# Low weights written over the raw weights, in one ring of seven buffers that TensorE's unit count releases

## The chip, the cores and the metric

The kernel runs on the 8 cores of one Trainium2 chip, the same program on each with its own rows of the sequence. The metric is the device time of the slowest core in microseconds.

## What is computed

A trunk of two layers over 1024 rows of width 1024 in fp32. Layer 0 has a gMLP mixer and a SwiGLU FFN, layer 1 sliding-window attention (chunks of 64, window 128, 16 query heads, 2 key/value heads, learned sinks) and a SwiGLU FFN of width 2816. Cut to what matters:

```python
for layer in range(DEPTH):
    if layer == N_A_LAYERS:
        k_band, v_band = shared_kv(h, kv_norm, w_kv, cos, sin)
    hn = rms_norm(h, norm_mix_pre[layer])
    mix = gmlp_mixer(hn, ...) if layer < N_A_LAYERS else swa_sink_mixer(hn, k_band, v_band, ...)
    h = h + rms_norm(mix, norm_mix_post[layer])
    ff = swiglu(rms_norm(h, norm_ffn_pre[layer]), f_w_gate_up[layer], f_w_down[layer])
    h = h + rms_norm(ff, norm_ffn_post[layer])
```

Each core holds 128 rows of its own ("own") and 64 rows before them ("halo"), which layer 0 computes as well; layer 1 needs the own rows alone.

## The kernel before

**Weights in units.** Every weight matrix is cut into units of 128 x 2048 fp32, 1 MiB, 99 in all and loaded in the order of use (`weights[i]`): gMLP value units 0 to 7, gate units 8 to 15, output units 16 to 23, first FFN gate-up 24 to 45 and down 46 to 56, key/value 57, query 58 to 61, attention output 62 to 65, second FFN gate-up 66 to 87 and down 88 to 98. The names `U_G0`, `U_D0`, `U_KV`, `U_Q`, `U_O`, `U_G1` and `U_D1` are the first units of these groups, and `U_MORE` is 63.

**A product in three passes.** To keep fp32 accuracy on fp32r matmuls, a unit passes through three engines. SP issues its load into a tile `raw` (`load_unit`, L400). ScalarE rounds it to a high half `WH` (`hi`, L915) and counts `w_hi`. VectorE subtracts, `WL = raw - WH` (`lo`, L1166), and counts `w_lo`. TensorE multiplies high x high and low x high with WH and then high x low with WL (`own_pass` L537, `halo_pass` L544); after the last low pass it counts `unit_done`. A unit is 12 matmuls of 512 columns for own rows, and 8 more for the halo in layer 0.

**Buffers.** There are 4 tiles each of raw (`NR`), WH and WL (`NW`), 8 KiB per partition each. Units 4 to 6 go into three further raw tiles laid over `HS` (`NR_FIRST`), which is free then. From unit 63 on, two more raw tiles (`NR_MORE`) lie over halo scratch that layer 1 doesn't use. `raw_plan` computes for each unit its tile, its use number and the unit that had the tile before. Load i waits on `w_lo` until VectorE has subtracted that former unit: four places back up to unit 62, six places back after it. High half i waits until TensorE has ended unit i - 4.

**What sets the order.** Each engine's program is written out by hand, and each runs in order. SP has one queue, so a wait of one load holds those behind it. Among the loads stand the loads of norm gains (`gain`), which wait for `x_ready`, `v_normed` or `y_gain`, and units 63 and 64 wait for `proj_free`. ScalarE and VectorE call `hi` and `lo` four units ahead of TensorE, between the activations, norms and splits of the stage. In the gate-up stages one turn c is two units: TensorE runs `slab_own` (or `slab`) on both and then `hidden_transposes` of the turn before (L652), which wait for VectorE's product `u_own` (L1383); on VectorE that product stands behind `lo` of unit 2c + 4. After each sub-layer a norm (`norm`, `new_own`) stands between the last unit and the next group, and on VectorE the low halves of the next group's units 1 to 3 come after the norm's own work: `lo(U_G1 + 1)`, unit 67, is the first low half after the norm that precedes the second FFN.

Of the kernel before, what the change touches and what calls it, by code (L numbers as in the profile page):

```python
# [19 lines left out]
F32R = mybir.dt.float32r  # L20
ACT = mybir.ActivationFunctionType
# [3 lines left out]
P = 128  # L25
# [21 lines left out]
UNIT = UK * BANK  # L47
# [13 lines left out]
U_G1 = U_O + 4  # L61
U_D1 = U_G1 + 2 * N_G
UNITS = U_D1 + N_DOWN
NR = 4
NW = 4

U_MORE = U_O + 1
NR_MORE = 2
NR_FIRST = 3
# [47 lines left out]
def raw_plan():  # L117

    ring, wide = list(range(NR)), [NR + r for r in range(NR_MORE)] + list(range(NR))
    plan, uses, last = [], {}, {}  # L120
    for i in range(UNITS):
        if i < NR:
            r = i
        elif i < NR + NR_FIRST:
            r = NR + NR_MORE + i - NR
        elif i < U_MORE:
            r = ring[(i - NR - NR_FIRST) % NR]
        else:
            r = wide[(i - U_MORE) % (NR + NR_MORE)]
        uses[r] = uses.get(r, 0) + 1  # L130
        plan.append((r, uses[r], last.get(r)))
        last[r] = i
    return plan


assert (U_MORE - NR - NR_FIRST) % NR == 0
RAW = raw_plan()


# [12 lines left out]
def build_trunk(nc, x_own, x_halo, weights, gains, b_twice, b_below, b_sign, ln_gb, ws_own, ws_halo, bs_own, bs_halo,  # L152
                rope_own, rope_halo, mask, sinks, out):
    KB = 1024
    place = {"at": -(-nc.sbuf_base // 64) * 64}

    def sb(name, shape, dtype=F32, at=None):
        size = int(np.prod(shape[1:])) * 4
        if at is None:
            at = place["at"]  # L160
            place["at"] = -(-(at + size) // 64) * 64
        return nc.alloc_sbuf_tensor_at(name, list(shape), dtype, offset=at)

    here = lambda: place["at"]

    raw = [sb(f"raw{r}", [P, UNIT]) for r in range(NR)]
    WH = [sb(f"WH{r}", [P, UNIT], F32R) for r in range(NW)]
    WL = [sb(f"WL{r}", [P, UNIT], F32R) for r in range(NW)]

    XS = sb("XS", [P, KT, 2 * TOK], F32R)  # L170
    at_hs = here()
# [27 lines left out]
    at_t = here()  # L199
# [8 lines left out]
    assert at_b == at_t + 12 * KB  # L208
    raw += [sb(f"raw{NR + r}", [P, UNIT], at=at_t + 4 * KB + r * 4 * UNIT) for r in range(NR_MORE)]
    raw += raw_first  # L210
    place["at"] = at_b + 8 * KB
    kv_halo = sb("kv_halo", [P, 2 * P], at=at_b)
    ka = sb("ka", [P, P], at=at_b + KB)
# [59 lines left out]
    w_hi, w_lo, unit_done = sem("w_hi"), sem("w_lo"), sem("unit_done")  # L273
# [34 lines left out]
    def f(ap):  # L308
        return ap.bitcast(F32)
# [23 lines left out]
    def own_part(x, ks, part):  # L333
        return x[:, ks, x.shape[2] - P:] if part else x[:, ks, 0:P]
# [38 lines left out]
    with nc.Block() as block:  # L373

        @block.sync
        def _(sp):
            def gain(dst, g, signal):
                sp.dma_start(dst[:, :], gains[g]).then_inc(signal, 16)

            def load_ln(s):  # L380

                if s >= 2:
                    sp.wait_ge(v_normed, s - 1)
                sp.dma_start(ln[s % 2][:, :, :], ln_gb[s]).then_inc(ln_loaded[s % 2], 16)

            def load_unit(i):
                r, _, before = RAW[i]
                if U_MORE <= i < U_MORE + NR_MORE:

                    sp.wait_ge(proj_free, S_KV + 1)  # L390
                else:

                    if before is not None:
                        sp.wait_ge(w_lo, before + 1)
                if i == 0:

                    sp.dma_start(raw[0][:, 0:UNIT // 2], weights[0, :, 0:UNIT // 2]).then_inc(first_loaded, 16)
                    sp.dma_start(raw[0][:, UNIT // 2:], weights[0, :, UNIT // 2:]).then_inc(loaded[0], 16)
                    return
                sp.dma_start(raw[r][:, :], weights[i]).then_inc(loaded[r], 16)  # L400

            def load_spatial():

                sp.wait_ge(x_tr, 3)
                sp.dma_start(ws_st[:, :, :], ws_own).then_inc(ws_loaded, 16)
                sp.dma_start(ws_st_h[:, :, :, :], ws_halo).then_inc(ws_loaded, 16)
                sp.dma_start(bs_o[:, :], bs_own).then_inc(bs_loaded, 16)
                sp.dma_start(bs_h[:, :], bs_halo).then_inc(bs_loaded, 16)

            def load_attention():  # L410
                sp.dma_start(rope_o[:, :, :], rope_own).then_inc(attn_loaded, 16)
                sp.dma_start(rope_h[CHUNK:P, :, :], rope_halo).then_inc(attn_loaded, 16)
                for g in range(NKV):
                    sp.dma_start(mask_t[g * HEAD:g * HEAD + 1, :], mask).then_inc(attn_loaded, 16)
                sp.dma_start(sink[:, :, :].rearrange("p a b -> p (a b)"), sinks.to_broadcast([P, 16])).then_inc(attn_loaded, 16)

            sp.dma_start(g_pre[0:1, :], gains[0, 0:1]).then_inc(g_row_loaded, 16)
            sp.dma_start(h_own[:, :], x_own).then_inc(x_loaded["o"], 16)
            sp.dma_start(h_halo[:, :], x_halo).then_inc(x_loaded["h"], 16)
            for i in range(UNITS):  # L420
                if i == 4:

                    sp.wait_ge(b_ready, N_V)
                    load_bias(sp, 1)
                if i == 7:
                    load_spatial()
                if i == 8:
                    load_ln(0)
                    load_ln(1)
                if i == 13:  # L430
                    load_attention()
                if i in (15, 18):
                    load_ln(i // 3 - 3)
                if i == 22:

                    sp.wait_ge(x_ready, X_BEFORE[1, "h"])
                    gain(g_pre, 1, g_pre_loaded)
                    sp.wait_ge(v_normed, N_V)
                    gain(g_post, 5, g_post_loaded)
                if i == U_G0 + 10:  # L440

                    sp.wait_ge(x_ready, X_BEFORE[2, "h"])
                    gain(g_pre, 2, g_pre_loaded)
                    gain(g_post, 6, g_post_loaded)
                    gain(g_q, 3, g_q_loaded)
                if i == U_G1:

                    sp.wait_ge(x_ready, X_BEFORE[3, "o"])
                    gain(g_pre, 4, g_pre_loaded)
                    gain(g_post, 7, g_post_loaded)  # L450
                if i == U_G1 + 10:

                    sp.wait_ge(y_gain, Y_BEFORE[4, "o"])
                    gain(g_post, 8, g_post_loaded)
                load_unit(i)
            for e, o in enumerate(own_halves(4)):
                sp.wait_ge(h_new, Y_BEFORE[4, "o"] + e + 1)
                sp.dma_start(out[:, half_of(o)], xn_own[:, half_of(o)]).then_inc(stored, 16)
            sp.wait_ge(stored, 32)
# [72 lines left out]
        def _(pe):  # L532


            def own_pass(x, part, w, u, tiles, width, first=None, last=None):
                for slot, k, dst in tiles:
                    mm = nc.tensor.matmul(dst, own_part(x, k, part), w[u % NW][:, slot * width:(slot + 1) * width],  # L537
                                          start=k == first, stop=k == last)
                return mm

            def halo_pass(w, u, tiles, width, first=None, last=None):

                for slot, k, dst, x in tiles:
                    mm = nc.tensor.matmul(dst, x[:, k, P:2 * P], w[u % NW][:, slot * width:(slot + 1) * width],  # L544
                                          start=k == first, stop=k == last)
                return mm

# [357 lines left out]
        def _(act):  # L905
            def hi(i):

                if i >= UNITS:
                    return
                r, uses, _ = RAW[i]  # L910
                act.wait_ge(loaded[r], 16 * uses)
                if i >= NW:

                    act.wait_ge(unit_done, i - NW + 1)
                nc.scalar.activation(WH[i % NW][:, :], raw[r][:, :], ACT.Copy).then_inc(w_hi, 1)  # L915

            def square_h(n, t, es=range(2)):
                if t == "h":
# [89 lines left out]
            for c in range(N_V + N_U):  # L1008
                hi(2 * c + NW)
                shift_halo(c, c, 2 * c)  # L1010
                gelu_own(c)
                if c == 1:
                    split_bias(1)
                if c == S_U + 2:

                    act.wait_ge(w_lo, NR + NR_FIRST)
                if c >= S_U + 2:
                    hidden_hi(c - S_U - 2)
                hi(2 * c + 1 + NW)
                gelu_halo(c)  # L1020
# [139 lines left out]
        def _(dve):  # L1160
            def lo(i):

                if i >= UNITS:
                    return
                dve.wait_ge(w_hi, i + 1)
                nc.vector.tensor_tensor(WL[i % NW][:, :], raw[RAW[i][0]][:, :], f(WH[i % NW][:, :]), ALU.subtract).then_inc(w_lo, 1)  # L1166

            G_PRE = {1: 16, 2: 32, 3: 48}

# [438 lines left out]
```

## Time and profile before

| What | Value |
|---|---|
| Median of 3 runs | 471.58 us (471.51 to 471.75) |
| The profiled execution | 472.7 us |
| Span of its slowest core, core 3 | 470.8 us (cores: 466.1 to 470.8) |
| Busy: TensorE matmul, VectorE, ScalarE, GpSimd | 447.6, 344.9, 277.2, 34.4 us |
| Moved by DMA | 112.43 MB, 239 GB/s on average |
| High halves (L915), low halves (L1166) | 98 of 1914 ns, 98 of 2287 ns |

The slowest core's first to last instruction is the span; the execution's own time has 1.9 us more around it. A busy matmul engine isn't one at its peak, since the ends of matmuls are modelled, so the pace of units is taken from starts. In the list of units, the first is loaded and split in two pieces, hence 98 whole ones. In timelines a row merges instructions that follow each other, with the start of the first and the length to the end of the last.

### The profile page before, as it was taken

The numbers are of one execution on the slowest core, as the hardware profiler recorded it, in microseconds if no ns is written. First come the engines' busy times: TensorE is split into PE (matmuls) and PEld (weight loads), VectorE is DVE, ScalarE is ACT, GpSimd is POOL, SyncE is SP. The second block draws the span as 40 slices with busy tenths as digits, with TensorE's granted clock in tenths as the row PEclk, the third lists the DMA queues.
The fourth block names the chain that finished last, engine by engine and source line by source line (L and its number), as shares of the span: only waits on it lengthen the run. The fifth ranks groups of instructions, "written<-read, shape, count | busy, mean of one in ns | idle before, by whom it ended". The sixth has DMA issues, their size and how long they took to land.

```text
span 470.8 us, 5428 instructions; the slowest of 8 cores (466.1 to 470.8 us)
## 1 busy us (share of the span) xinstructions
PE 447.6 (95%) x2120; PEld 355.8 (76%) x2120; DVE 344.9 (73%) x339; ACT 277.2 (59%) x310; POOL 34.4 (7%) x54
## 2 busy tenths in 40 slices
PE   8699999999999999999999999988899999898994
PEld 7488886776888787888888888877567778676873
DVE  4866879876447869576767564569997898788775
ACT  3966565434326757656564634374677965777662
POOL 4004010000002330000000000121001000000000
PEclk9899999999999999999999999989999999999999
DMA  7999739856261399986646665422899499999971
GB/s 210 328 307 338 244 125 275 285 190 213 110 235 42 117 322 275 336 311 220 243 180 219 237 244 205 168 89 90 262 326 346 152 307 306 347 345 347 342 270 45
DMA packets 17516, 112.43 MB, mean 239 GB/s; under 512 B 2499, under 2 KB 2499, under 8 KB 4942
## 3 DMA queue, kind: packets, MB, share of 16 engines
q1 hardware_dynamic: 17474, 112.05, 70.1%
q8 instruction: 17, 0.28, 0.2%
q14 instruction: 9, 0.07, 0.1%
q10 hardware_dynamic: 16, 0.03, 0.0%
HBM read 111.55 MB, written 0.52 MB: 238 GB/s over the span
## 4 chain that ended last, share of the span: by engine, by line
PE 64%; DMA 14%; DVE 12%; ACT 5%; issue 2%; POOL 1%; DVEq 0%; ACTq 0%; POOLq 0%
PE ps L537 33%; PE ps L544 22%; DMA raw<-weights 12%; DVE WL L1166 7%; ACT WH L915 3%; DMA b_low<-b_below 2%; PE ps L666 1%; PE ps L667 1%; PE ps L652 1%; PE ps L665 1%; PE ps L654 1%; PE ps L637 1%; ACT prob L1115 1%; DVE b_sum L1243 1%; DVE XS L1197 1%
## 5 line engine op out<-in xcount | busy, mean ns | idle before, releaser
L1166 DVE TENSOR_TENSOR WL<-raw,WH 128x2048 fp32r<-128x2048 f32 x98 | 223.4, 2287 | 70.9 <-ACT WH L915 69.9
L915 ACT ACTIVATE WH<-raw 128x2048 fp32r<-128x2048 f32 x98 | 187.0, 1914 | 88.1 <-PE ps L537 54.0
L537 PE MATMUL ps<-WH,XS 128*128 128x512 f32 (+1 forms) x496 | 123.6, 390 | 4.2 <-ACT XS L958 2.9
L537 PEld LDWEIGHTS ps<-WH,XS 128*128 128x128 f32 x496 | 91.4, 188 | 23.5 <-ACT WH L1000 2.7
L537 PE MATMUL ps<-WL,XS 128*128 128x512 f32 (+1 forms) x248 | 66.1, 388 | 0.1
L537 PE MATMUL ps<-WH,HS 128*128 128x512 f32 x240 | 59.8, 391 | 0.1
L537 PEld LDWEIGHTS ps<-WL,XS 128*128 128x128 f32 x248 | 46.4, 189 | 9.9 <-DVE WL L1166 0.5
L537 PEld LDWEIGHTS ps<-WH,HS 128*128 128x128 f32 x240 | 44.7, 188 | 9.8 <-issue 0.5
L544 PE MATMUL ps<-WH,XS 128*128 128x512 f32 (+1 forms) x160 | 44.7, 403 | 0.5 <-DVE XS L1197 0.5
L544 PE MATMUL ps<-WL,XS 128*128 128x512 f32 (+1 forms) x160 | 43.2, 394 | 0.0
L544 PEld LDWEIGHTS ps<-WL,XS 128*128 128x128 f32 x160 | 30.6, 197 | 6.2 <-DVE WL L1166 0.2
L544 PEld LDWEIGHTS ps<-WH,XS 128*128 128x128 f32 x160 | 29.4, 195 | 7.6 <-DVE XS L1197 1.6
L970 ACT ACTIVATE shift<-ps 64x512 f32<-64x512 f32 x19 | 11.3, 595 | 39.3 <-PE ps L537 39.2
L537 PE MATMUL ps<-WL,HS 128*128 128x512 f32 x120 | 32.5, 392 | 0.2 <-DVE WL L1166 0.2
L537 PEld LDWEIGHTS ps<-WL,HS 128*128 128x128 f32 x120 | 22.3, 188 | 5.4 <-DVE WL L1166 0.8
L544 PE MATMUL ps<-WH,HS 128*128 128x512 f32 x76 | 21.0, 398 | 0.0
L544 PE MATMUL ps<-WL,HS 128*128 128x512 f32 x76 | 20.4, 390 | 0.0
L652 PE MATMUL ps<-ident,u_own 128*128 128x128 f32 x60 | 13.5, 275 | 4.2 <-DVE u_own L1383 3.6
L544 PEld LDWEIGHTS ps<-WL,HS 128*128 128x128 f32 x76 | 14.3, 188 | 3.1
L544 PEld LDWEIGHTS ps<-WH,HS 128*128 128x128 f32 x76 | 13.8, 188 | 3.7 <-issue 0.8
L485 POOL TENSOR_SCALAR y_ms_h<-y_ssq_h 64x1 f32<-64x1 f32 x2 | 0.4, 183 | 209.5 <-ACT xn_halo L938 209.5
L695 PE MATMUL ps<-ident 128*128 128x128 f32 x104 | 14.2, 296 | 1.6 <-POOL ident L466 1.6
(172 smaller groups left out, 410.9 us busy)
## 6 DMA issues: line engine op xcount, KB each, us to landing
raw<-weights SPq DMA_DIRECT2D x98, 1024.0 KB, 8.3
ln<-ln_gb SPq DMA_DIRECT2D x4, 512.0 KB, 12.5
g_post<-gains SPq DMA_DIRECT2D x4, 512.0 KB, 10.4
g_pre<-gains SPq DMA_DIRECT2D x3, 512.0 KB, 9.8
raw<-weights SPq DMA_DIRECT2D x2, 512.0 KB, 9.3
h_own<-x_own SPq DMA_DIRECT2D x1, 512.0 KB, 4.1
g_q<-gains SPq DMA_DIRECT2D x1, 512.0 KB, 11.6
y<-xn_own SPq DMA_DIRECT2D x2, 256.0 KB, 2.1
```

Of the source, the lines that this page charges most:

```text
L537: mm = nc.tensor.matmul(dst, own_part(x, k, part), w[u % NW][:, slot * width:(slot + 1) * width], start=k == first, stop=k == last)
L544: mm = nc.tensor.matmul(dst, x[:, k, P:2 * P], w[u % NW][:, slot * width:(slot + 1) * width], start=k == first, stop=k == last)
L637: mm = nc.tensor.transpose(view[:, i, :], src[0:r, k * P:(k + 1) * P], ident[0:r, 0:r])
L652: mm = nc.tensor.transpose(dst[:, 0:P], u_own[r][:, i * P:(i + 1) * P], ident[:, :])
L654: mm = nc.tensor.transpose(dst[:, P:2 * P], u_pad[r][:, i * P:(i + 1) * P], ident[:, :])
L665: nc.tensor.matmul(ps[:, MIX, c], ws_oo[:, g, :], v_own[:, w], start=True, stop=False)
L666: nc.tensor.matmul(ps[:, MIX, c], ws_h[:, g, 0:P], v_halo[:, w], start=False, stop=True)
L667: mm = nc.tensor.matmul(ps[0:HALO, MIX + 1, c], ws_h[:, g, P:P + CHUNK], v_halo[:, w], start=True, stop=True)
L695: nc.tensor.transpose(ps[:, bank, 0:P], ident[:, :], ident[:, :])
L915: nc.scalar.activation(WH[i % NW][:, :], raw[r][:, :], ACT.Copy).then_inc(w_hi, 1)
L970: nc.scalar.activation(shift[e % 2][:, :], ps[HALO:P, 2 + j % 2, :], ACT.Copy).then_inc(shifted, 1)
L1166: nc.vector.tensor_tensor(WL[i % NW][:, :], raw[RAW[i][0]][:, :], f(WH[i % NW][:, :]), ALU.subtract).then_inc(w_lo, 1)
```

## The change

The tile WL goes: VectorE writes the low half over the raw weights, and TensorE reads it there. The space makes seven raw tiles instead of four (`NR`) and five high halves instead of four (`WB`). Since the low half now lives in the raw tile, load i waits on `unit_done`, for TensorE's end of the unit that had the tile before. That is seven places back from unit 17 to 62. Units 0 to 9 have fresh tiles (7 to 9 are now those over HS), and 10 to 16 follow units 0 to 6, ten places back. From unit 65 on there are nine tiles and the wait is nine places back; 63 and 64 still wait for `proj_free`. High half i waits for unit i - 5. `NW` stays 4 and still says how far ahead `hi` and `lo` are called, so the order of the calls on every engine is the same.

```diff
--- before.py
+++ after.py
@@ -61,8 +61,9 @@
 U_G1 = U_O + 4
 U_D1 = U_G1 + 2 * N_G
 UNITS = U_D1 + N_DOWN
-NR = 4
+NR = 7
 NW = 4
+WB = 5
 
 U_MORE = U_O + 1
 NR_MORE = 2
@@ -117,6 +118,8 @@
 def raw_plan():
 
     ring, wide = list(range(NR)), [NR + r for r in range(NR_MORE)] + list(range(NR))
+    turn = (U_MORE - NR - NR_FIRST) % NR
+    wide = wide[:NR_MORE] + ring[turn:] + ring[:turn]
     plan, uses, last = [], {}, {}
     for i in range(UNITS):
         if i < NR:
@@ -133,7 +136,6 @@
     return plan
 
 
-assert (U_MORE - NR - NR_FIRST) % NR == 0
 RAW = raw_plan()
 
 
@@ -163,9 +165,9 @@
 
     here = lambda: place["at"]
 
+    at_raw = here()
     raw = [sb(f"raw{r}", [P, UNIT]) for r in range(NR)]
-    WH = [sb(f"WH{r}", [P, UNIT], F32R) for r in range(NW)]
-    WL = [sb(f"WL{r}", [P, UNIT], F32R) for r in range(NW)]
+    WH = [sb(f"WH{r}", [P, UNIT], F32R) for r in range(WB)]
 
     XS = sb("XS", [P, KT, 2 * TOK], F32R)
     at_hs = here()
@@ -208,6 +210,10 @@
     assert at_b == at_t + 12 * KB
     raw += [sb(f"raw{NR + r}", [P, UNIT], at=at_t + 4 * KB + r * 4 * UNIT) for r in range(NR_MORE)]
     raw += raw_first
+
+    WL = [sb(f"WL{r}", [P, UNIT], F32R, at=at) for r, at in enumerate(
+        [at_raw + r * 4 * UNIT for r in range(NR)] + [at_t + 4 * KB + r * 4 * UNIT for r in range(NR_MORE)] +
+        [at_hs + r * 4 * UNIT for r in range(NR_FIRST)])]
     place["at"] = at_b + 8 * KB
     kv_halo = sb("kv_halo", [P, 2 * P], at=at_b)
     ka = sb("ka", [P, P], at=at_b + KB)
@@ -391,7 +397,7 @@
                 else:
 
                     if before is not None:
-                        sp.wait_ge(w_lo, before + 1)
+                        sp.wait_ge(unit_done, before + 1)
                 if i == 0:
 
                     sp.dma_start(raw[0][:, 0:UNIT // 2], weights[0, :, 0:UNIT // 2]).then_inc(first_loaded, 16)
@@ -532,16 +538,19 @@
         def _(pe):
 
 
+            def half_weights(w, u):
+                return WH[u % WB] if w is WH else WL[RAW[u][0]]
+
             def own_pass(x, part, w, u, tiles, width, first=None, last=None):
                 for slot, k, dst in tiles:
-                    mm = nc.tensor.matmul(dst, own_part(x, k, part), w[u % NW][:, slot * width:(slot + 1) * width],
+                    mm = nc.tensor.matmul(dst, own_part(x, k, part), half_weights(w, u)[:, slot * width:(slot + 1) * width],
                                           start=k == first, stop=k == last)
                 return mm
 
             def halo_pass(w, u, tiles, width, first=None, last=None):
 
                 for slot, k, dst, x in tiles:
-                    mm = nc.tensor.matmul(dst, x[:, k, P:2 * P], w[u % NW][:, slot * width:(slot + 1) * width],
+                    mm = nc.tensor.matmul(dst, x[:, k, P:2 * P], half_weights(w, u)[:, slot * width:(slot + 1) * width],
                                           start=k == first, stop=k == last)
                 return mm
 
@@ -909,10 +918,10 @@
                     return
                 r, uses, _ = RAW[i]
                 act.wait_ge(loaded[r], 16 * uses)
-                if i >= NW:
-
-                    act.wait_ge(unit_done, i - NW + 1)
-                nc.scalar.activation(WH[i % NW][:, :], raw[r][:, :], ACT.Copy).then_inc(w_hi, 1)
+                if i >= WB:
+
+                    act.wait_ge(unit_done, i - WB + 1)
+                nc.scalar.activation(WH[i % WB][:, :], raw[r][:, :], ACT.Copy).then_inc(w_hi, 1)
 
             def square_h(n, t, es=range(2)):
                 if t == "h":
@@ -1013,7 +1022,7 @@
                     split_bias(1)
                 if c == S_U + 2:
 
-                    act.wait_ge(w_lo, NR + NR_FIRST)
+                    act.wait_ge(unit_done, NR + NR_FIRST)
                 if c >= S_U + 2:
                     hidden_hi(c - S_U - 2)
                 hi(2 * c + 1 + NW)
@@ -1163,7 +1172,7 @@
                 if i >= UNITS:
                     return
                 dve.wait_ge(w_hi, i + 1)
-                nc.vector.tensor_tensor(WL[i % NW][:, :], raw[RAW[i][0]][:, :], f(WH[i % NW][:, :]), ALU.subtract).then_inc(w_lo, 1)
+                nc.vector.tensor_tensor(WL[RAW[i][0]][:, :], raw[RAW[i][0]][:, :], f(WH[i % WB][:, :]), ALU.subtract).then_inc(w_lo, 1)
 
             G_PRE = {1: 16, 2: 32, 3: 48}
```

**SP's queue from load 62 on, before.** `raw_49` to `raw_52` are raw tiles 0 to 3, `raw_96` and `raw_97` the two extra tiles; the rows are loads 62 to 71 with two gains between 65 and 66.

```order
L400 DMA raw_52<-weights 128x2048 [waits w_lo]
L400 DMA raw_96<-weights 128x2048 [waits proj_free]
L400 DMA raw_97<-weights 128x2048 [waits proj_free]
L400 DMA raw_49<-weights 128x2048 [waits w_lo]
L378 DMA g_pre<-gains 128x1024 [waits x_ready]
L378 DMA g_post<-gains 128x1024
L400 DMA raw_50<-weights 128x2048 [waits w_lo]
L400 DMA raw_51<-weights 128x2048 [waits w_lo]
L400 DMA raw_52<-weights 128x2048 [waits w_lo]
L400 DMA raw_96<-weights 128x2048 [waits w_lo]
L400 DMA raw_97<-weights 128x2048 [waits w_lo]
L400 DMA raw_49<-weights 128x2048 [waits w_lo]
```

**The same place now.** `raw_49` to `raw_55` are raw tiles 0 to 6.

```order
L406 DMA raw_52<-weights 128x2048 [waits unit_done]
L406 DMA raw_96<-weights 128x2048 [waits proj_free]
L406 DMA raw_97<-weights 128x2048 [waits proj_free]
L406 DMA raw_53<-weights 128x2048 [waits unit_done]
L384 DMA g_pre<-gains 128x1024 [waits x_ready]
L384 DMA g_post<-gains 128x1024
L406 DMA raw_54<-weights 128x2048 [waits unit_done]
L406 DMA raw_55<-weights 128x2048 [waits unit_done]
L406 DMA raw_49<-weights 128x2048 [waits unit_done]
L406 DMA raw_50<-weights 128x2048 [waits unit_done]
L406 DMA raw_51<-weights 128x2048 [waits unit_done]
L406 DMA raw_52<-weights 128x2048 [waits unit_done]
```

No load has moved against the others. What each waits for has: the count of low halves has become the count of ended units, for 66 to 71 of units 57 to 62 (before: of low halves 60 to 65), and 65 waits for unit 56.

**SP's queue at the start, from load 7 to 11, before.** `raw_64` to `raw_66` are the tiles over HS.

```order
L408 DMA bs_h<-bs_halo 64x8
L400 DMA raw_49<-weights 128x2048 [waits w_lo]
L384 DMA ln_110<-ln_gb 128x1024
L384 DMA ln_111<-ln_gb 128x1024
L400 DMA raw_50<-weights 128x2048 [waits w_lo]
L400 DMA raw_51<-weights 128x2048 [waits w_lo]
L400 DMA raw_52<-weights 128x2048 [waits w_lo]
L400 DMA raw_49<-weights 128x2048 [waits w_lo]
```

**The same place now.**

```order
L414 DMA bs_h<-bs_halo 64x8
L406 DMA raw_64<-weights 128x2048
L390 DMA ln_122<-ln_gb 128x1024
L390 DMA ln_123<-ln_gb 128x1024
L406 DMA raw_65<-weights 128x2048
L406 DMA raw_66<-weights 128x2048
L406 DMA raw_49<-weights 128x2048 [waits unit_done]
L406 DMA raw_50<-weights 128x2048 [waits unit_done]
```

Loads 7 to 9 have lost their wait, and 10 and 11 wait for TensorE's end of units 0 and 1 instead of low halves 3 and 7.

## Rows read from the trace of the kernel before

**Rows 1.** The cores: span, mean granted TensorE clock.

```profile
core 3: 470.8 us, clock 0.991
...
core 5: 468.7 us, clock 0.991
```

**Rows 2.** Windows of core 3: busy us by engine, clock, DMA share, GB/s.

```profile
260.00:270.00 10.00, 10.00 (x47) 8.28 (x46) 6.03 (x7) 5.97 (x5) 0.00 (x0) 1.00 0.63 221
...
380.00:390.00 10.00, 10.00 (x48) 8.20 (x47) 10.00 (x9) 6.45 (x6) 0.00 (x0) 1.00 0.98 295
390.00:400.00 10.00, 10.00 (x47) 8.22 (x46) 7.66 (x6) 5.90 (x7) 0.00 (x0) 1.00 1.00 313
...
410.00:420.00 10.00, 9.69 (x44) 7.74 (x43) 8.68 (x7) 7.77 (x8) 0.00 (x0) 1.00 1.00 343
```

**Rows 3.** Timeline of ScalarE, core 3: start, length, instruction, idle before it.

```profile
403.76 1.92 ACT L915 ACTIVATE WH<-raw 128x2048 fp32r<-128x2048 f32 x1 [0.53 <-DMA raw<-weights]
...
459.26 1.92 ACT L915 ACTIVATE WH<-raw 128x2048 fp32r<-128x2048 f32 x1 [0.55 <-DMA raw<-weights]
```

**Rows 4.** Timeline of TensorE, core 3: low passes of units 64 and 65.

```profile
357.24 1.07 PE L537 MATMUL ps<-WL,OS 128*128 128x512 f32 x4
...
359.96 1.08 PE L537 MATMUL ps<-WL,OS 128*128 128x512 f32 x4
```

**Rows 5.** Timeline of TensorE, core 3, second FFN: transposes, and the last unit.

```profile
378.22 0.41 PE L652 MATMUL ps<-ident,u_own 128*128 128x128 f32 x2 [0.45 <-DVE u_own L1383]
...
383.97 0.38 PE L652 MATMUL ps<-ident,u_own 128*128 128x128 f32 x2
...
401.06 0.38 PE L652 MATMUL ps<-ident,u_own 128*128 128x128 f32 x2
...
408.55 0.41 PE L652 MATMUL ps<-ident,u_own 128*128 128x128 f32 x2 [1.64 <-DVE u_own L1383]
...
439.14 0.38 PE L652 MATMUL ps<-ident,u_own 128*128 128x128 f32 x2
...
462.13 1.99 PE L537 MATMUL ps<-WH,HS 128*128 128x512 f32 x8
```

**Rows 6.** Timeline of SP's queue, core 3: loads 72 and 73.

```profile
360.39 11.04 SPq L400 DMA_DIRECT2D raw<-weights  x2
```

**Rows 7.** DMA, core 3: 40 slices of 328 to 470 us; issues; load 73's.

```profile
GB/s 88 314 288 302 286 353 337 337 372 323 309 5 39 415 293 305 298 300 312 298 332 369 335 346 330 355 348 344 351 337 358 318 358 342 330 358 74 0 0 148
...
raw<-weights SPq DMA_DIRECT2D x36, 1024.0 KB, 14.3
...
raw<-weights SPq DMA_DIRECT2D x1, 1024.0 KB, 5.8
```

**Rows 8.** Timeline of TensorE, core 5: the same transposes, and the last unit.

```profile
384.09 0.38 PE L652 MATMUL ps<-ident,u_own 128*128 128x128 f32 x2
...
460.04 1.98 PE L537 MATMUL ps<-WH,HS 128*128 128x512 f32 x8
```

**Rows 9.** Timeline of core 3: loads 59 and 60, unit 53's end, high halves 59, 60.

```profile
291.32 4.86 SPq L400 DMA_DIRECT2D raw<-weights  x2
...
300.39 1.07 PE L537 MATMUL ps<-WL,HS 128*128 128x512 f32 x4
...
312.10 3.71 ACT L915 ACTIVATE WH<-raw 128x2048 fp32r<-128x2048 f32 x2
```

**Rows 10.** Groups of VectorE by shape: busy us, mean ns, idle before.

```profile
L1166 DVE TENSOR_TENSOR WL<-raw,WH 128x2048 fp32r<-128x2048 f32 x98 | 223.4, 2287 | 70.9 <-ACT WH L915 69.9 <-POOL h_rstd_o L493 0.9
L1383 DVE SCALAR_TENSOR_TENSOR u_own<-ps,h_rstd_o,u_own 128x256 f32<-128x256 f32 x22 | 10.4, 473 | 2.4 <-ACT u_own L1068 2.4
L1231 DVE TENSOR_TENSOR HS<-ps,HS 128x256 fp32r<-128x256 f32 x22 | 9.0, 410 | 0.0
...
L1209 DVE TENSOR_TENSOR t_halo<-t_halo,g_post 64x1024 f32<-64x1024 f32 x2 | 2.5, 1237 | 2.6 <-ACT xn_halo L938 2.6
...
L1192 DVE TENSOR_TENSOR xn_halo<-h_halo,g_pre 64x1024 f32<-64x1024 f32 x1 | 1.2, 1218 | 0.1
```

## Prediction

> **What bounds the kernel now.** I read the cores first, then the windows, then TensorE's timeline and what its gaps wait for. The profiled execution took 472.7 us; its slowest core, core 3, spans 470.8 us, core 5 468.7 us [rows 1]. TensorE is busy nearly throughout, so only its gaps, and the time hidden in long units, can be won. The windows show where loads matter. In layer 0's FFN the DMA engines are busy 0.63 of the time and TensorE is full; from 380 us on the DMA share is 0.98 to 1.00 and TensorE falls below 10 in 10 [rows 2]. There ScalarE starts each high half the moment its load lands: unit 80's at 403.76 us, unit 98's (the last) at 459.26 us [rows 3]. So the second FFN is paced by the stream of loads.
>
> What that costs is read on TensorE. A pair of gate-up units with its transposes takes 5.70 us when nothing is late (from 383.97 to 401.06 us are three pairs); a unit without transposes takes 2.72 us, as between the two low passes of [rows 4]. Against this pace [rows 5]: 401.06 to 408.55 us is one pair, 1.79 us too long; 408.55 to 439.14 us is five pairs, 2.09 us too long; 439.14 to 462.13 us is one pair and six units, 5.70 + 16.32 us, and 0.97 us too long. Sum 4.85, so **4.9 us**. The gap of 1.64 us at 408.55 us is the same wait: the transposes wait for VectorE's u_own, which stands behind unit 80's low half, and 403.76 + 1.92 + 2.29 + 0.47 = 408.4 us. The 0.45 us at 378.22 us is not of this kind: there VectorE is catching up after the norm, with all data landed.
>
> **Loads of the second FFN.** Load 73 is the last piece of an SP row that starts at 360.39 us and runs 11.04 us, so it was issued at about 371.1 us [rows 6]: it waited for low half 67, which comes after the norm. Meanwhile the DMA engines ran dry: in slices of 3.55 us from 328 us, the eleventh to thirteenth (363.5 to 374.2 us) moved 309, 5 and 39 GB/s, where 345 is usual later (the first row of [rows 7]). That is (36 + 340 + 306) x 3.55 = 2.4 MB, or 2.3 loads of 1.05 MB. In the changed kernel load 73 waits for TensorE's end of unit 64, load 74 for unit 65 and load 75 for unit 66, the first after the norm. Units 64 and 65 end at 358.3 and 361.0 us (starts plus lengths of [rows 4]). So load 73 is queued 12.8 us earlier, load 74 right behind it, before the queue empties, and the hole is filled. From load 73's old landing, 376.9 us (371.1 plus the 5.8 us in the last row of [rows 7]), to 459.24 us there are 25.5 loads (one half-size gain among them), 3.23 us each. So the hole is worth 2.3 x 3.23 = 7.5 us by bytes; I take **7 us**. Load 62, which goes out before the norm of layer 0 has ended instead of after it, helps the loads behind it by at most part of one load more, and isn't counted. The last load would then land at 452.2 us.
>
> TensorE needs less. At its own pace unit 98 starts at 462.13 - 4.9 = 457.2 us, and its low half, ready 1.92 + 2.29 us after landing and wanted 1.8 us into the unit, asks for a landing by 454.8 us. That is 4.4 us ahead of the old 459.2 us, and the shift offers 7. At unit 80 the data was 1.8 us late, also under 7. After that TensorE, not the DMA engines, paces the stage, and the 4.9 us on core 3 are all won. Later in the stage a load is issued nine units ahead, 9 x 2.72 = 24.5 us at least, while a load in the full queue takes about 14 us to land (the second row of [rows 7]), so the issue doesn't bind again.
>
> **The other cores.** Core 5 starts the stage latest: from its transposes at 384.09 to its last unit at 460.04 us are 75.95 us, against 462.13 - 383.97 - 4.85 = 73.3 us at full pace [rows 8]. It wins 2.7 us and ends at 466.0 us; core 3 ends at 465.9 us. The slowest core goes from 470.8 to 466.0 us: **4.8 us**.
>
> **Loads elsewhere.** Through layer 0 release by TensorE seven units back comes within about 1 us of release by VectorE four back. After the norm of layer 0 it is much earlier (28 to 33); across norm boundaries it is later: load 60 is the second of the two in the row at 291.32 us, so it was issued by 296.2 us, and now waits for unit 53, whose low pass ends at 301.5 us. ScalarE wants it as the second of two at 312.10 us, at 314.0 us, so even at 12 us to land it costs nothing [rows 9]. At the start loads 7 to 9 wait for nothing and 10 to 16 for the unit ten back: all earlier or equal, under TensorE's full queue. The SP waits for x_ready, v_normed and y_gain stand where they were, and the last loads before them are no later than the waits. Price: 0.
>
> **The fifth high buffer.** It lets every other high half start one unit earlier. TensorE waits for none of them where they were held by it. Price 0, between 0 and the 0.45 us at 378.22 us, which VectorE's catch-up sets and I don't count.
>
> **Writing in place.** 99 low halves are written over their input. The trace has none in this shape. The nearest rows: t_halo over itself takes 1237 ns, xn_halo from two others 1218 ns at the same 64x1024 [rows 10]. That is 19 ns more for half the length, so from 0 to 0.04 us for each of 2287 ns. Where VectorE is behind (four low halves after the norm) that is at most 0.16 us. I take 0. Elsewhere a pair costs VectorE 2 x 2.29 + 0.47 + 0.41 = 5.46 us of 5.69 us [rows 10]: only 0.23 us of cover in the second FFN. The Trainium skill ("VectorE: DVE Perf Modes", mode 2x_2P) warns that an output over its own input changes behaviour where two elements are handled per cycle, and adds that fp32 tensor_tensor can't enter that mode. By that the in-place price would be zero too, and the slower rival below loses weight.
>
> **Sum.** 472.7 - 4.8 = 467.9 us on the profiled execution's own time. The median of the runs, 471.58 us, lies 1.1 us below that execution. If the 1.1 us is everywhere, the new median is 466.8 us; if it is load waits that the change removes anyway, 467.9 us. I take the middle, **467.3 us**.
>
> **Rivals.**
> *A. The rate, not the hole, is the limit.* With the hole filled, all cores stream without a pause from 329 us on. For: between 380 and 400 us, at a share near 1.00, the core moved only 295 and 313 GB/s against 343 later [rows 2]. If all 25.5 loads from 369.9 us (load 73's new landing) go at their mean, 304 GB/s or 3.45 us each, the last lands at 457.9 us, 1.3 us earlier than now. The time is then 470.3 us; at 295 GB/s nothing is won. Against: from 410 us on, with all cores streaming, the rate is 343 and more. The Trainium skill ("HBM Reference", Specifications) gives two cores that share a domain about 358 GB/s each. By that figure, as an estimate, 25.5 loads take 75 us and end near 445 us, so the whole 4.9 us would stand with more to spare; the rates between 380 and 400 us fall short of it, and the measurement decides.
>
> *B. It doesn't do what it says.* Seven buffers released by TensorE hold a unit longer than four released by VectorE, and both give about the same issue times. For: the first FFN. Against: load 73. Time 471.6 us.
>
> *C. Slower: VectorE becomes the bound.* The mechanism is the in-place write in the second FFN, with its cover of 0.23 us for two subtractions. If each took 0.35 us more (15%), four low halves after the norm cost 1.4 us, 14 pairs (0.70 - 0.23) each cost 6.6 us, and three places in the norms and attention some 1 us. That is 9.0 us, less the 4.9 us of load waits: 471.6 + 4.1 = 475.7 us. It decides from about 0.25 us per subtraction. Against: the nearest rows allow 0.04.
>
> **Numbers.** About 0.2% (0.9 us) is what a measurement can tell from no change. Forecast 0.66; A 0.17 (0.10 of it still over 0.2% faster, 0.07 not); B 0.04; C 0.13, in which I count whatever else would make VectorE or the later releases bind. Faster 0.76, same 0.11, slower 0.13. The range goes down to 466.0 us, which adds the 0.8 us of catch-up and rounding to the lower sum, and up to 470.9 us, which takes in A's time and leaves out C and some of the ties.
>
> **What would show it.** Right: load 73 issued near 358 us, no slice near 0 GB/s between 360 and 374 us, ScalarE's waits for loads gone until late, low halves still at 2.29 us, the pair at 5.69 us from 384 us to the end, TensorE's last unit starting near 457 us. Wrong: low halves over 2.4 us (C), a stage still tied to landings (A), or issue times as before (B).

## The result, and the profile after

The median is 467.82 us (467.32 to 467.98, 4 runs) against 471.60 us before, a ratio of 0.9918 (95% interval 0.9901 to 0.9935): 3.8 us or 0.8% faster. The forecast was 467.3 us.

In what follows, executions in which some cores were granted a mean TensorE clock of 0.96 or less are left out (their slowest cores span 474 us and more, whatever the kernel here); where a kernel has no other, the text says so.

The cores after, as in [rows 1]:

```profile
core 1: 465.5 us, clock 0.990
...
core 5: 465.4 us, clock 0.990
```

Core 1 is the slowest now, with core 5 just behind; both had been above 468 us. (Core 3 has 463.9 us at a clock of 0.997, so core 1 is the fairer one to read.) SP's queue where loads 73 to 75 go out, the first of them at 357.87 us (start, length, instructions), as in [rows 6]:

```profile
357.87 11.29 SPq L406 DMA_DIRECT2D raw<-weights  x3
369.21 0.43 SPq L384 DMA_DIRECT2D g_post<-gains  x1
```

The DMA engines in 40 slices of 328 to 470 us, and the time from issue to landing, as in [rows 7]:

```profile
GB/s 106 318 316 298 309 330 342 342 337 323 353 348 366 322 293 358 325 325 321 367 351 342 337 353 344 355 335 332 351 330 346 369 330 224 12 0 0 0 148 0
...
raw<-weights SPq DMA_DIRECT2D x36, 1024.0 KB, 12.7
```

The hole is gone: the eleventh to thirteenth slices moved 353, 348 and 366 GB/s where they had moved 309, 5 and 39. The windows of core 1, as in [rows 2] for core 3:

```profile
260.00:270.00 10.00, 10.00 (x47) 8.28 (x46) 8.81 (x10) 7.30 (x8) 0.00 (x0) 1.00 0.58 210
...
380.00:390.00 10.00, 10.00 (x48) 8.21 (x47) 10.00 (x9) 7.17 (x8) 0.00 (x0) 1.00 1.00 338
390.00:400.00 10.00, 10.00 (x47) 8.22 (x46) 10.00 (x9) 8.11 (x7) 0.00 (x0) 1.00 0.99 333
...
410.00:420.00 10.00, 10.00 (x48) 8.20 (x47) 9.51 (x8) 7.33 (x8) 0.00 (x0) 1.00 1.00 350
440.00:450.00 10.00, 10.00 (x46) 8.29 (x45) 6.70 (x4) 5.75 (x3) 0.00 (x0) 1.00 0.75 261
```

The DMA engines are still full, but TensorE is full too, 10.00 in each of these windows, and by 450 us the loads are over. ScalarE's high halves show how far ahead the data runs (start, length, instruction, idle before it), as in [rows 3]:

```profile
429.89 3.72 ACT L924 ACTIVATE WH<-raw 128x2048 fp32r<-128x2048 f32 x2
...
434.87 1.92 ACT L924 ACTIVATE WH<-raw 128x2048 fp32r<-128x2048 f32 x1 [1.25 <-DMA raw<-weights]
...
450.06 1.92 ACT L924 ACTIVATE WH<-raw 128x2048 fp32r<-128x2048 f32 x1 [0.57 <-DMA raw<-weights]
```

ScalarE meets its first late load only at 434.87 us (unit 93), and the last one, unit 98, is there at 450.06 us. TensorE in the second FFN, as in [rows 5] (L661 are the transposes that were L652):

```profile
377.76 0.41 PE L661 MATMUL ps<-ident,u_own 128*128 128x128 f32 x2 [0.45 <-DVE u_own L1392]
383.48 0.38 PE L661 MATMUL ps<-ident,u_own 128*128 128x128 f32 x2
...
400.59 0.38 PE L661 MATMUL ps<-ident,u_own 128*128 128x128 f32 x2
...
434.75 0.38 PE L661 MATMUL ps<-ident,u_own 128*128 128x128 f32 x2
...
456.76 1.98 PE L546 MATMUL ps<-WH,HS 128*128 128x512 f32 x8
```

From 400.59 to 434.75 us are six pairs, 5.69 us each: full pace to the end. From 383.48 us to the last unit are 73.28 us. The prediction's full pace was 73.3 us. The catch-up gap of 0.45 us after the norm stands as before. And the subtraction in place (group by shape: busy us, mean ns), as in [rows 10]:

```profile
L1175 DVE TENSOR_TENSOR WL<-raw,WH 128x2048 fp32r<-128x2048 f32 x98 | 222.1, 2285 | 39.8 <-ACT WH L924 38.7 <-POOL h_rstd_o L499 0.9
```

The mean is 2285 ns, against 2287 before.

### The profile page after: what moved, and what is told of

Same layout as the page of the kernel before. It is cut to its first block, busy times and chain, and to the rows that moved or that the text cites. A ratio compares the mean times of both kernels' runs of the same rounds, so it can differ in the third digit from the quotient of the medians.

```text
span 465.5 us, 5427 instructions; the slowest of 8 cores (462.1 to 465.5 us)
## 1 busy us (share of the span) xinstructions
PE 446.2 (96%) x2120; PEld 356.3 (77%) x2120; DVE 343.2 (74%) x339; ACT 274.2 (59%) x310; POOL 35.1 (8%) x54
## 4 chain that ended last, share of the span: by engine, by line
PE 81%; DVE 9%; ACT 4%; DMA 2%; issue 2%; POOL 1%; DVEq 0%; ACTq 0%; POOLq 0%
PE ps L546 50%; PE ps L553 22%; DVE WL L1175 3%; ACT WH L924 2%; DMA b_low<-b_below 2%; PE ps L661 1%; PE ps L675 1%; PE ps L676 1%; PE ps L674 1%; PE ps L663 1%; PE ps L646 1%; ACT xn_own L956 1%; ACT prob L1124 1%; DVE b_sum L1252 1%; DVE h_own L1234 0%
## 5 line engine op out<-in xcount | busy, mean ns | idle before, releaser
L1175 DVE TENSOR_TENSOR WL<-raw,WH 128x2048 fp32r<-128x2048 f32 x98 | 222.1, 2285 | 39.8 <-ACT WH L924 38.7
L924 ACT ACTIVATE WH<-raw 128x2048 fp32r<-128x2048 f32 x98 | 185.3, 1912 | 23.9 <-PE ps L546 15.9
L972 ACT ACTIVATE HS<-ps 128x384 fp32r<-128x384 f32 (+2 forms) x26 | 12.7, 489 | 11.6 <-PE ps L663 11.1
L1390 DVE TENSOR_TENSOR u_halo<-ps,shift 64x512 f32<-64x512 f32 x11 | 7.5, 681 | 15.9 <-ACT shift L979 15.9
L1077 ACT ACTIVATE u_own<-ps,h_rstd_o 128x256 f32<-128x256 f32 x22 | 10.5, 476 | 13.5 <-PE ps L546 13.2
```

The lines of the kernel that those rows point to most:

```text
L924: nc.scalar.activation(WH[i % WB][:, :], raw[r][:, :], ACT.Copy).then_inc(w_hi, 1)
L972: nc.scalar.activation(hid_hs(e, slice(0, tok)), view[..., 0:tok], ACT.Copy).then_inc(hs_hi, 1)
L1077: nc.scalar.activation(u_own[c % 2][:, 0:256], ps[:, j % 2, 0:256], ACT.Silu, scale=h_rstd["o"][:, 0:1]).then_inc(act_own, 1)
L1175: nc.vector.tensor_tensor(WL[RAW[i][0]][:, :], raw[RAW[i][0]][:, :], f(WH[i % WB][:, :]), ALU.subtract).then_inc(w_lo, 1)
L1390: nc.vector.tensor_tensor(u_halo[r][:, :], ps[0:HALO, 2 + b, :], shift[(S_G0 + c) % 2][:, :], ALU.add).then_inc(ffn_added, 1)
```

## The experiments

The theory: before, the DMA engines ran dry for some 7 us at the norm ahead of the second FFN, since load 73 waited for low half 67, and the stream never made that up; with the hole filled, TensorE paces the stage. The rivals: the fifth high half, the release by TensorE or the in-place scheme as such, the depth as such, and a stage that is tied to the stream whatever is filled.

**Hold load 73 alone.**

```diff
+                if i == U_G1 + 7:
+                    sp.wait_ge(w_lo, U_G1 + 2)
```

> The changed kernel, with one wait more: load 73 also waits until low half 67, the first after the norm, is done, as it did before. Loads 74 on wait for what is left of their own rules. Theory (the hole): load 73 goes out near 370.6 us, the DMA engines run dry from 367 to 373 us, the last load lands at 457 to 459 us, and nearly the whole gain is lost: 470.5 to 471.6 us. Rival (fifth high buffer, or loads elsewhere): the time stays at 467.8 us within 0.5.

It was run twice, the second time for an interval.

> The changed kernel with load 73 held until low half 67 is done, a second time for an interval. Theory (the hole): 470.5 to 471.6 us. Rival: 467.8 us.

The first gave 471.29 us, its one execution that counts; the second a ratio to the kernel before of 0.9993 (0.9980 to 1.0005). (Its mean, 471.9 us, is 0.3 us above the expected range, on a chip where the kernel before has 472.2 us.) One wait on one load of 99 takes back the whole gain. The DMA slices of the second run (328 to 470 us) and SP's queue:

```profile
GB/s 28 337 272 312 298 318 351 358 332 309 339 12 35 351 256 293 337 300 351 339 316 365 344 335 321 344 372 346 325 337 362 323 344 348 337 404 60 0 0 148
```

```profile
371.16 1.27 SPq L408 DMA_DIRECT2D raw<-weights  x3
```

The hole is back in the same two slices, 12 and 35 GB/s, and loads 73, 74 and 75 leave together at 371.16 us. In-place writing, seven tiles and five high halves are all still there.

**Four high halves instead of five.**

```diff
-WB = 5
+WB = 4
```

> The changed kernel with four high halves instead of five (high half i waits for unit i - 4 again); seven raw tiles and the low halves in place stay. Theory (the hole): 467.4 to 468.3 us. Rival (fifth high buffer): 469 us or more.

The first run has no execution that counts; in its profile the four cores with a clock of 0.99 span 465.0 to 465.8 us, as the changed kernel's do. So it was run again.

> The changed kernel with four high halves, a second time, since the first has no undisturbed time. Theory (the fifth high buffer is worth nothing here): 467.4 to 468.3 us. Rival: 469 us or more.

The second gave 467.53, 467.98 and 468.06 us, ratio 0.9903 (0.9876 to 0.9930). The fifth high half is worth nothing that can be measured in this order of calls. On the slowest core of each, ScalarE's waits for TensorE (us in total, times, longest) are 65.7 us with four and 15.9 us with five, and neither is in TensorE's way:

```profile
ACT WH L924 <- PE ps L546: 65.7, 40, 6.5
```

**Fewer raw tiles.** `NR = 5` and `NR = 6` instead of 7.

> The changed kernel with a ring of five raw tiles (seven in the second FFN): load 73 waits for unit 66, the first after the norm, that is until about 369 us, load 72 for unit 65. Theory (the hole): it comes back but for the 2 us by which unit 66's end is ahead of low half 67; 470.0 to 471.0 us. Rival (releases by TensorE as such): 467.8 us, as with seven.

> The changed kernel with a ring of six raw tiles (eight in the second FFN): load 73 waits for unit 65 (360.6 us) and load 74 for unit 66 (about 368.8 us). Theory (the hole): load 73 bridges it, since it lands near 370 us with 74 queued; 467.6 to 468.6 us. Rival (depth counts as such, each tile the same): half way between five and seven tiles, about 469.2 us.

Five tiles: ratio 0.9992 (0.9981 to 1.0002), no measurable gain; the theory had left 0.6 to 1.6 us, so this expectation missed. Six tiles: 467.18 and 467.60 us, its two executions that count, so the whole gain as far as two can tell. The DMA slices, 328 to 470 us, first of five tiles, then of six:

```profile
GB/s 28 282 314 307 314 312 298 330 383 332 339 55 185 316 293 290 320 307 348 348 353 332 342 344 316 346 337 362 346 348 335 367 314 325 335 293 42 0 0 148
```

```profile
GB/s 69 344 275 310 294 309 360 342 342 323 388 205 305 310 287 291 346 312 346 351 362 351 328 335 332 342 330 342 360 353 332 342 358 328 203 0 5 0 148 0
```

With five, two slices of 55 and 185 GB/s are left of the hole, less than before; with six, one slice of 205. That five tiles still win nothing is in part the price of another stage: in layer 0's gMLP mixer TensorE waits for a hidden half that stands behind a late load, on the slowest core, core 0,

```profile
134.31 1.19 PE L553 MATMUL ps<-WH,HS 128*128 128x512 f32 x4 [1.16 <-DVE HS L1242]
```

and by 1.5 and 0.9 us on cores 3 and 4. Neither the kernel before nor the changed one has this wait, nor has the ring of six. So the ring of five doesn't test the hole alone. With six, ScalarE has the last unit here, and TensorE starts it at 456.71 us:

```profile
452.93 1.92 ACT L924 ACTIVATE WH<-raw 128x2048 fp32r<-128x2048 f32 x1 [0.57 <-DMA raw<-weights]
```

So it isn't each tile that counts the same: the sixth tile brings everything, the seventh nothing that the time shows.

**More bytes in the stage.** One, and then three, loads more into a tile that nobody reads.

```diff
+                if i in SPARE:
+                    if SPARE.index(i):
+                        sp.wait_ge(spare_loaded, 16 * SPARE.index(i))
+                    sp.dma_start(spare[:, :], weights[i]).then_inc(spare_loaded, 16)
```

> The changed kernel, with one load more: after load 77 the same unit is loaded again into a tile that nobody reads. Theory (TensorE paces the second FFN now, and the last load lands 4.2 us before it is wanted): the last landing moves from 450.0 to about 453.2 us and the time stays at 467.8 us within 0.5. Rival (the stage is still tied to the stream): 3 us longer, 470.9 us.

> As the run with one load more, but three, after loads 77, 82 and 87. Theory (4.2 us to spare): the last landing moves by 9.4 us to about 459.4 us, 5.2 us later than TensorE wants it, and the time is about 473 us (472 to 474). Rival (stream still the bound without spare): 477.2 us. Rival (the stream isn't near any bound): 467.8 us.

One more: 467.69 us, ratio 0.9918 (0.9904 to 0.9933), the same as without it, with the last high half of its slowest core (core 3) at 453.25 us, where the changed kernel's slowest core (core 1) has 450.06:

```profile
453.25 1.92 ACT L932 ACTIVATE WH<-raw 128x2048 fp32r<-128x2048 f32 x1 [0.53 <-DMA raw<-weights]
```

A megabyte more costs nothing. Three more: 474.18 us, ratio 1.0054 (1.0040 to 1.0067), slower than the kernel before. ScalarE's last high half, and TensorE's transposes, with three more (core 3):

```profile
458.17 1.92 ACT L932 ACTIVATE WH<-raw 128x2048 fp32r<-128x2048 f32 x1 [0.53 <-DMA raw<-weights]
```

```profile
423.05 0.41 PE L669 MATMUL ps<-ident,u_own 128*128 128x128 f32 x2 [0.18 <-DVE u_own L1400]
...
432.32 0.66 PE L669 MATMUL ps<-ident,u_own 128*128 128x128 f32 x2 [3.38 <-DVE u_own L1400]
432.63 3.76 PE L554 MATMUL ps<-WH,HS 128*128 128x512 f32 x8
...
440.88 0.38 PE L669 MATMUL ps<-ident,u_own 128*128 128x128 f32 x2
...
462.91 1.98 PE L554 MATMUL ps<-WH,HS 128*128 128x512 f32 x8
```

The time is 1.2 us longer than the 473 us expected, and it isn't lost where it was expected. From 440.88 us to the last unit are 22.03 us, one pair and six units at full pace: the last unit is not late at all. The longest wait is at 432.32 us: the product that these transposes need stands behind unit 88's low half, and the third extra load went out just before unit 88's. Of the 7.5 us by which core 3's stage is longer than 73.28 us, 1.1 us are lost up to 423.05 us, 3.6 us in the pair up to 432.32 us, and 2.9 us in the pair after it, in which no gap stands. There the matmuls themselves are slow, eight of them in 3.76 us where they otherwise take 1.98. The windows of core 3 show why (us, busy us by engine, clock, DMA share, GB/s):

```profile
434.00:436.00 2.00, 2.00 (x6) 1.55 (x5) 1.27 (x2) 2.00 (x3) 0.00 (x0) 0.50 0.98 320
```

After 3.38 us without a matmul TensorE was granted 0.50 of its clock, the 1.2 GHz level, until about 438 us. Four more cores show 0.50 to 0.56 in that window, after gaps of 3.48 to 3.82 us; cores 0 and 6, with gaps of 3.01 and 3.21 us there, stay at 1.00, while core 4 fell to 0.50 after a gap of 2.81 us; so the length of the gap alone doesn't say whether the clock falls. In the kernel before no load wait of the stage is longer than 1.6 us, and core 3's clock stays at 1.00 around it.

**The old scheme with one tile more.** The kernel before, its ring one tile longer from unit 73 on.

```diff
+        else:
+            r = ([NR + NR_MORE + NR_FIRST] + [wide[(j - U_MORE) % (NR + NR_MORE)] for j in range(U_SPARE, U_SPARE + NR + NR_MORE)])[
+                (i - U_SPARE) % (NR + NR_MORE + 1)]
...
+                if i == U_SPARE:
+                    sp.wait_ge(unit_done, U_G1)
```

> The kernel before (low halves in tiles of their own, loads released by low halves, four high halves) with one raw tile more from unit 73 on, laid over the attention output's tile, which is free once unit 65 has ended. Load 73 then goes out at about 361 us, load 74 still waits for low half 67 at 371 us. Theory (the hole, each load that bridges it counts): 2 to 3 of the 4 to 5 us, since one load fills half of it; 468.6 to 469.8 us. Rival (the gain needs the release by TensorE or the in-place scheme): 471.6 us.

468.24 us, ratio 0.9934 (0.9921 to 0.9948): 3.4 us gained, better than the 468.6 to 469.8 us expected. SP's queue and the DMA slices:

```profile
360.83 0.33 SPq L407 DMA_DIRECT2D raw_spare<-weights  x1
370.86 2.53 SPq L407 DMA_DIRECT2D raw<-weights  x2
```

```profile
GB/s 166 316 307 284 299 320 323 342 339 328 291 254 180 272 318 291 314 321 353 337 353 346 346 337 351 330 348 360 323 355 355 335 335 353 312 18 0 5 148 0
```

Load 73 at 360.83 us keeps the engines at 254 and 180 GB/s until load 74 comes at 370.86 us, and ScalarE has the last unit at 453.36 us, in time for TensorE. Neither the in-place write nor a ring that TensorE releases is needed for most of the gain: it takes one buffer that is free before the norm (its single load waits for TensorE's end of unit 65, since the tile lies over the attention output).

**A version that goes on.** The fifth high half allows the next unit to be split before a norm, where VectorE idles. On both engines, in `norm(1)` and `norm(2)`:

```diff
-                u = LAST_UNIT[n] + 1 - ENDS + NW
+                u = LAST_UNIT[n] + 1 - ENDS + NW + 1
+                hi(u - 1)
                 shift_y(n)
...
-                u = LAST_UNIT[n] + 1 - ENDS + NW
+                u = LAST_UNIT[n] + 1 - ENDS + NW + 1
+                lo(u - 1)
                 add_halo(n)
...
-            lo(U_Q)
             xt_lo(2, "q", 1)
```

> A version that uses the fifth high buffer: in both norms that layer 0's sub-layers end with, ScalarE and VectorE split the next unit (24, 57) before the norm, where VectorE idles for 8 us, and every split up to two stages later moves up one slot, so that one low half (2.29 us) leaves VectorE's work after the norm. Theory: the gaps before the key transposes (1.31 us) and at the start of the first FFN (0.6 us) go, 1 to 2.5 us faster than the changed kernel: 465.3 to 466.8 us. Rival (a later link of the norm's chain takes over): 467.8 us.

466.49 us, ratio 0.9892 (0.9878 to 0.9907). The changed kernel with its harmless extra load, on the same chip, had 467.69 us. So this beats both kernels, by 1.2 us beyond the change (the two intervals overlap slightly, five executions of 467.30 to 468.60 us against four of 465.81 to 467.30). VectorE's low halves around the norm that ends layer 0, first in the changed kernel (core 1), then here (core 2):

```profile
289.24 2.29 DVE L1175 TENSOR_TENSOR WL<-raw,WH 128x2048 fp32r<-128x2048 f32 x1 [2.24 <-ACT WH L924]
305.46 2.28 DVE L1175 TENSOR_TENSOR WL<-raw,WH 128x2048 fp32r<-128x2048 f32 x1
320.35 2.28 DVE L1175 TENSOR_TENSOR WL<-raw,WH 128x2048 fp32r<-128x2048 f32 x1
323.14 2.28 DVE L1175 TENSOR_TENSOR WL<-raw,WH 128x2048 fp32r<-128x2048 f32 x1
```

```profile
294.73 2.29 DVE L1174 TENSOR_TENSOR WL<-raw,WH 128x2048 fp32r<-128x2048 f32 x1 [2.24 <-ACT WH L924]
306.42 2.28 DVE L1174 TENSOR_TENSOR WL<-raw,WH 128x2048 fp32r<-128x2048 f32 x1
322.12 2.28 DVE L1174 TENSOR_TENSOR WL<-raw,WH 128x2048 fp32r<-128x2048 f32 x1
```

One moved from behind the norm into the idle time ahead of it. TensorE's key transposes and the first FFN's second set of transposes, first in the changed kernel, then here:

```profile
182.44 0.30 PE L661 MATMUL ps<-ident,u_own 128*128 128x128 f32 x1 [0.61 <-DVE u_halo L1400]
...
328.08 0.27 PE L826 MATMUL ps<-ident,krot_halo 64*128 64x64 f32 x1 [1.31 <-DVE krot_halo L1436]
```

```profile
183.40 0.30 PE L661 MATMUL ps<-ident,u_own 128*128 128x128 f32 x1 [0.61 <-DVE u_halo L1400]
...
327.67 0.27 PE L826 MATMUL ps<-ident,krot_halo 64*128 64x64 f32 x1
```

The gap of 1.31 us is gone: between these two places are 144.27 us instead of 145.64, 1.37 us less, and that is about the size of the gain. The gap of 0.61 us in the first FFN stands, so one of the two gaps that were expected to go did not: moving unit 24's halves bought nothing there.

**And one step more.** That gap waits for VectorE's halo product, which stands behind low half 31; here it comes first (`halo_silu` on ScalarE and the product on VectorE ahead of `hi` and `lo` of unit 2c + 1).

> The version that splits units 24 and 57 before the norms, and in the first FFN the halo's activation and its product ahead of the odd unit's halves on ScalarE and VectorE. Theory: TensorE's gap of 0.61 us at 183.4 us, which waits for that product behind low half 31, goes: 0.4 to 0.8 us faster than the version without it, 465.7 to 466.1 us. Rival (VectorE's waits for ScalarE there move it elsewhere): 466.5 us, or up to 467 us where the other turns lose cover.

> The same version as the run before it of this name, a second time, since that has no undisturbed time of the slowest core. Its four cores of the undisturbed die span 460.6 to 463.3 us. Theory: 465.0 to 466.1 us. Rival: 466.5 us or more.

The gap is gone: in the first run core 1's transposes at 181.81 us have no wait.

```profile
181.81 0.27 PE L661 MATMUL ps<-ident,u_own 128*128 128x128 f32 x1
```

But in all executions of both runs some cores were granted 0.96 of the clock or less (476.0 us and up; ratios 1.011 and 1.012), so the time of the slowest core stays open. In the second run's profile (span, clock):

```profile
core 1: 475.8 us, clock 0.951
core 2: 462.1 us, clock 0.999
...
core 5: 463.1 us, clock 0.990
core 6: 474.2 us, clock 0.958
```

The cores at 0.985 of the clock or more span at most 462.1 to 464.5 us, by execution, against 464.0 to 465.5 us for the slowest core of the version without this step. That points to a gain and isn't a measured one: it compares fewer cores, on another chip.

## Why the prediction was right, point by point

- **The hole.** Load 73 goes out at 357.87 us (forecast 358.3), the two empty slices are full, and holding that load alone brings back the old time. This step is shown, not only argued.
- **Its worth.** 7 us were taken. On core 1, before:

```profile
457.65 1.92 ACT L915 ACTIVATE WH<-raw 128x2048 fp32r<-128x2048 f32 x1 [0.57 <-DMA raw<-weights]
```

There ScalarE starts the last high half 7.6 us earlier now, at 450.06 us. On core 3, which the prediction read, it starts it at 447.04 us, where the forecast had 452.2 us:

```profile
447.04 1.92 ACT L924 ACTIVATE WH<-raw 128x2048 fp32r<-128x2048 f32 x1 [1.37 <-DMA raw<-weights]
```

Over the eight cores the last one starts 6.7 to 12.2 us earlier. The term was mis-sized, by 0.6 us on core 1 and by 5 us on core 3, of which 2.0 us is that core 3 reaches the stage earlier in this execution (381.99 instead of 383.97 us). The miss cost nothing, since TensorE can't use it.
- **What TensorE can use of it.** 4.9 us on core 3: from 381.99 us to its last unit at 455.26 us are 73.3 us, the pace's own, where there were 78.2. Its span fell by 6.9 us, and the other 2.0 us come from ahead of the stage, at a clock of 0.997 against 0.991; no term of the sum has them. On core 1 the stage is 4.2 us shorter (77.52 to 73.28) and starts 0.5 us later. The data has little to spare: a last high half 3.2 us later cost nothing (one load more), one 8.1 us later (three more, 458.17 us) went with 6.5 us more (474.18 less 467.69), lost further ahead.
- **The other cores.** Forecast for the slowest span 466.0 us, measured 465.5 us.
- **Loads elsewhere and the fifth high half.** Priced at 0; four high halves give the same time. TensorE is full from 260 to 270 us as before, and from the transposes near 182 us to the key transposes near 328 us core 1 takes 145.64 us in both kernels.
- **Writing in place.** Priced at 0, bound 0.04 us; measured 2285 ns against 2287. Rival C is out by its own mechanism. By the Trainium skill ("VectorE: DVE Perf Modes", Mode 2×_2P) fp32 tensor_tensor stays out of the mode in which an output over its input matters, and the row agrees.
- **The rate (rival A).** Out: with all cores streaming the core moved 338 and 333 GB/s from 380 to 400 us. The estimate from the Trainium skill's figure ("HBM Reference", Specifications), near 358 GB/s for each of two cores that share a domain, is 2 to 8% above what the full windows show here, 333 to 350 GB/s. The whole 4.9 us stood, as that estimate would have it.
- **The median.** Of the 1.1 us between the profiled execution and the median before, half was taken off. The runs put the median at 467.82 us, at the upper of the two values, 467.9 us. The step was mis-sized by 0.5 us, and the gain is 3.8 us where 4.3 were forecast. It would fit that the 1.1 us was load waits, which the change removed; that isn't shown, since no trace of a median execution before was kept, and the profiled execution after took 467.32 us, not the 467.9 us of the sum.
- **Where the data is wanted first.** The prediction tested unit 80 and the last unit. The run with three loads more shows a place with less to spare, unit 88, behind whose low half the last gate-up product but one stands. It didn't matter for the change.

The weakest step was rival A's weight of 0.17: the low rate from 380 to 390 us comes with the hole, and the 313 GB/s after it is the lowest of the eight cores, see below.

## What to carry to other kernels

Where a stage is paced by a stream of loads, look for when the stream last ran dry, not at the stage: a wait of one load behind a norm, 90 us before the end, cost all that a ring of seven tiles won, and one buffer that is free before the norm wins most of it. Compare how much earlier the data comes with how much earlier the engine can use it; beyond that more buffers bought nothing here (the seventh tile, the fifth high half), while a different order of the splits did: work moved into VectorE's idle time ahead of a norm.

## What the runs showed of the hardware that was not expected

After the hole the stream ran slower for a short while, at a DMA share near 1.00. The prediction's 295 and 313 GB/s from 380 to 400 us are core 3's. On core 1 the kernel before has:

```profile
380.00:390.00 10.00, 10.00 (x47) 8.20 (x46) 9.56 (x8) 6.09 (x5) 0.00 (x0) 1.00 1.00 308
390.00:400.00 10.00, 10.00 (x46) 8.21 (x46) 8.63 (x8) 7.44 (x8) 0.00 (x0) 1.00 1.01 345
```

From 380 to 390 us all eight cores moved 295 to 314 GB/s before, 304 to 314 with the hole put back by one wait, and 317 to 341 in the changed kernel. From 390 to 400 us the means of the eight cores are 334, 339 and 343 GB/s, so little is left of it. Before, all cores had stopped together, at 10 to 125 GB/s from 365 to 370 us, which may be the reason; it wasn't tried. As an estimate from these means, 27 GB/s less for 10 us is 0.27 MB, or 0.8 us of the stream on top of the hole itself. And a wait can cost TensorE more than its length: in the run with three loads more, the pair after a gap of 3.38 us took 2.9 us longer, at 0.50 of the clock.
